# First mixer of an eight-core encoder: convolutions of the first half between the input projections

## What was changed

The tiles of x lie contiguously in a second copy (xh) made by the host and are loaded in one run per partition. The input projection is reordered: the four groups of a come first, the U groups as q = 4, 5 from weights in a buffer of their own, and the last 14 projections (LATE_ORDER) stand in one list (PLAN) with the first half's 16 convolution units, the pooling products and the first steps of the first half's LayerNorm; the second half's units follow. The copies into phases are split in two parts of positions and over two queues, SyncE's and GpSimd's. SyncE's loads of the convolution tables wait for the first tile of x. In the second layer's mixer the centre tap has three buffers in place of two, and ScalarE computes it right after the products.

```diff
+PARTS = ((0, 4 * MT), (4 * MT, M4))
-ROWS = {0: (2, 3), 5: (0, 1)}
+ROWS = {4: (2, 3), 5: (0, 1)}
-IN_ORDER += [(q, t) for t in (3, 4, 5) for q in range(4)] + [(q, t) for q in (4, 5) for t in range(6)]
+IN_ORDER += [(q, 3) for q in range(4)] + [(q, t) for q in (4, 5) for t in range(3)]
+LATE_ORDER = [(q, t) for q in (4, 5) for t in (3, 4, 5)] + [(q, t) for t in (4, 5) for q in range(4)]
+MIX_COUNT = {6: 2, 7: 2, 8: 3, 9: 3, 10: 3, 11: 3, 12: 4, 13: 4}
+PLAN = []
+for _n, (_q, _t) in enumerate(LATE_ORDER):
+    PLAN.append(("in", _q, _t))
+    for _g in (2 * _n, 2 * _n + 1) if _n < 8 else ():
+        PLAN.append(("conv", 0, _g))
+        if _g >= 2:
+            PLAN.append(("stats", 0, _g - 2))
+    if _n == 8:
+        PLAN += [("stats", 0, 14), ("stats", 0, 15), ("chain",)]
+    elif _n > 8:
+        PLAN.append(("step",))
+    _m = sum(MIX_COUNT.get(_i, 0) for _i in range(_n))
+    PLAN += [("mix", *_x) for _x in MIXES[_m:_m + MIX_COUNT.get(_n, 0)]]
+for _g in range(16):
+    PLAN.append(("conv", 1, _g))
+    if _g >= 2:
+        PLAN.append(("stats", 1, _g - 2))
+    PLAN.append(("step",))
+    if _g in (8, 9, 12, 13):
+        PLAN.append(("natural", (8, 9, 12, 13).index(_g)))
...
+        xhs.append(np.ascontiguousarray(h0.T.reshape(8, 128, NT, TT).transpose(1, 2, 0, 3).reshape(128, NT, NCH * TT)))
...
+    xh = dram("xh", [128, NT, NCH * TT], "ExternalInput")
+    x_rows = hb[:, :, :].rearrange("p c t -> p (c t)").rearrange("p (n r) -> p n r", n=NT)
+    x_tiles = x_rows.rearrange("p n (c w) -> p n c w", c=NCH)
+    w_in_late = aview(8 * T, 2, 2048)
...
+    cms = [cb2[:, 0, :], cb2[:, 1, :], gb2[:, :, :].rearrange("p s w -> p (s w)").bitcast(F32)]
...
-                    mm_group(bk, TT, 8, lambda k: w[:, k, part * 128:part * 128 + 128], lambda k: hb[:, k, a:b]).then_inc(*done(*e))
+                    mm_group(bk, TT, 8, lambda k: w[:, k, part * 128:part * 128 + 128], lambda k: x_tiles[:, t, k, :]).then_inc(*done(*e))
...
         def conv(h, g):
-            if h == 0 and g % 4 == 0:
-                pe.wait_ge(*at(f"x4{g // 4}", "all"))
+            if g % 4 == 0:
+                pe.wait_ge(*at(f"x4_sp{g // 4}", h))
+                pe.wait_ge(*at(f"x4_pool{g // 4}", h))
-            b = g % 4
+            b = next(rot) % 6 if h == 0 else g % 4
...
         def m0_conv():
+            for kind, *key in PLAN:
+                if kind == "in":
+                    m0_in([key])
+                elif kind == "conv":
+                    conv(*key)
+                elif kind == "mix":
+                    mix(*key)
+                elif kind == "stats":
+                    conv_stats(*key)
...
             def centre(j):
-                if j >= 2:
-                    act.wait_ge(*at("y", h, j - 2, 2))
-                act.activation(out=cb2[:, j % 2, 0:nh], in_=cvb[:, j, 1:nh + 1], func=AF.Identity,
+                if j >= 3:
+                    act.wait_ge(*at("y", h, j - 3, 2))
+                act.activation(out=cms[j % 3][:, 0:nh], in_=cvb[:, j, 1:nh + 1], func=AF.Identity,
...
                 if kind == "p":
                     products(j)
-                    if j < 2:
-                        centre(j)
+                    centre(j)
                 else:
                     for x in range(3):
                         bg.unit()
-                    if j + 2 < 8:
-                        centre(j + 2)
...
+                elif kind == "chain":
+                    for _ in sums:
+                        pass
+                    bg.begin(a_chain(0))
+                elif kind == "step":
+                    bg.unit()
+                elif kind == "natural":
+                    natural(0, *key)
...
+        def to_phases(j, part):
+            m0, m1 = PARTS[part]
+            pool.wait_ge(*at("a", j, (3, 5)[part]))
+            if part:
+                pool.wait_ge(*at(f"x4_pool{j}", 0))
+            for f in (2, 3):
+                for i in range(4):
+                    pool.dma_start(out=x4(4 * j + i)[32 * f:32 * f + 32, m0:m1], in_=a_row(j)[32 * i:32 * i + 32, f, m0:m1]) \
+                        .then_inc(*done(f"x4_pool{j}", part if (f, i) == (3, 3) else (part, f, i), by=16))
...
-            pool.dma_start(out=hb[:, :, t * TT:(t + 1) * TT], in_=xT[:, :, t * TT:(t + 1) * TT]).then_inc(*done(f"x{t}", "x", by=16))
+            pool.dma_start(out=x_rows[:, t], in_=xh[:, t], max_dma_last_dim=8192).then_inc(*done(f"x{t}", "x", by=16))
+        for q in (4, 5):
+            pool.dma_start(out=w_in_late[:, q - 4].rearrange("p (k m) -> p k m", k=8), in_=wA[in_groups[q]], max_dma_last_dim=4096).then_inc(*done(f"w_in{q}", by=16))
         pool.dma_start(out=poolw[:, :, :], in_=poolw_d[:, :, :]).then_inc(*done("pw", by=16))
-        load_a(A0["out0"] + 3)
+        for j in range(4):
+            to_phases(j, 0)
+        for j in range(4):
+            to_phases(j, 1)
+            load_a(A0["out0"] + j)
         m0_out()
...
+        sp.wait_ge(*at("x0", "x"))
         sp.dma_start(out=wtab[:, :], in_=wtab_d[:, :]).then_inc(*done("wtab", by=16))
...
+        for part, (m0, m1) in enumerate(PARTS):
+            for j in range(4):
+                sp.wait_ge(*at("a", j, (3, 5)[part]))
+                if part:
+                    sp.wait_ge(*at(f"x4_sp{j}", 0))
+                for f in (0, 1):
+                    for i in range(4):
+                        sp.dma_start(out=x4(4 * j + i)[32 * f:32 * f + 32, m0:m1], in_=a_row(j)[32 * i:32 * i + 32, f, m0:m1]) \
+                            .then_inc(*done(f"x4_sp{j}", part if (f, i) == (1, 3) else (part, f, i), by=16))
-        for j in range(4):
-            sp.wait_ge(*at("a", j, 5))
-            for f in range(4):
-                for i in range(4):
-                    sp.dma_start(out=x4(4 * j + i)[32 * f:32 * f + 32, :], in_=a_row(j)[32 * i:32 * i + 32, f, :]) \
-                        .then_inc(*done(f"x4{j}", "all" if (f, i) == (3, 3) else (f, i), by=16))
```

More of the change, by code:

```diff
@@ L150, in host_layout @@
     meta = f("meta_tokens")
-    xts = []
+    xts, xhs = [], []
     for b in range(x.shape[0]):
@@ L154, in host_layout @@
         xts.append(np.ascontiguousarray(h0.T.reshape(8, 128, T).transpose(1, 0, 2)))
-    return dict(pt=pt, wA=wA, wB=wB, poolw=poolw, p4=p4, wtab=wtab, ctab=ctab), xts
+        xhs.append(np.ascontiguousarray(h0.T.reshape(8, 128, NT, TT).transpose(1, 2, 0, 3).reshape(128, NT, NCH * TT)))
+    return dict(pt=pt, wA=wA, wB=wB, poolw=poolw, p4=p4, wtab=wtab, ctab=ctab), xts, xhs
 class Events:
@@ L291, in ac32 @@
     def ac32(h, g, k=1):
-        x = 2 * MH * h + MH * (g % 2)
-        return hbf[:, g // 2, x:x + k * MH]
+        x = MH * (16 * h + g)
+        return hbf[:, :, :].rearrange("p c t -> p (c t)")[:, x:x + k * MH]
     conv_regions = [hrb[:, 4 + i, T:2 * T] for i in range(4)]
@@ L319, in program @@
     zsq = zz[:, :, :, :].rearrange("p a c w -> p (a c w)").bitcast(F32).rearrange("p (c w) -> p c w", c=NCH)
-    a_order = [GA_M0IN + 5, GA_M0IN, GA_M0IN + 1, GA_M0IN + 2, GA_M0IN + 3, GA_M0IN + 4]
+    in_groups = [GA_M0IN, GA_M0IN + 1, GA_M0IN + 2, GA_M0IN + 3, GA_M0IN + 5, GA_M0IN + 4]
+    a_order = in_groups[:4]
     a_order += list(range(GA_M0OUT, GA_M0OUT + 4))
@@ L328, in program @@
     a_order += [g for h in range(2) for g in range(GA_F1UP, GA_F1UP + 22)]
-    A0 = {"in": 0, "out0": 6, ("f0", 0): 10, ("f0", 1): 32, ("m1", 0): 54, ("m1", 1): 70, ("f1", 0): 86, ("f1", 1): 108}
+    A0 = {"in": 0, "out0": 4, ("f0", 0): 8, ("f0", 1): 30, ("m1", 0): 52, ("m1", 1): 68, ("f1", 0): 84, ("f1", 1): 106}
     b_order = list(range(8)) * 2 + list(range(8, 16)) + list(range(8, 11))
@@ L409, in pool_sum_ready @@
         return ("pool_sum", g, "all")
-    def mixes_of(u):
-        return MIXES[u * 24 // 16:(u + 1) * 24 // 16]
     def tensor(pe):
@@ L473, in ln_chain, with m0_in @@
                     yield
[L475 to L479, removed]
+        def m0_in(order):
+            for q, t in order:
+                if q < 4:
+                    w = group(A0["in"] + q)
+                else:
+                    pe.wait_ge(*at(f"w_in{q}"))
+                    w = w_in_late[:, q - 4].rearrange("p (k m) -> p k m", k=8)
+                if q == 0 or (q, t) in ((4, 4), (4, 5)):
                     pe.wait_ge(*at(f"x{t}", "x"))
@@ L484, in m0_in @@
                     pe.wait_ge(*claim(bk, ("m0_ev", q, t, part)))
-                    mm_group(bk, TT, 8, lambda k: w[:, k, part * 128:part * 128 + 128], lambda k: hb[:, k, a:b]).then_inc(*done(*e))
-                group_end[A0["in"] + q] = e
+                    mm_group(bk, TT, 8, lambda k: w[:, k, part * 128:part * 128 + 128], lambda k: x_tiles[:, t, k, :]).then_inc(*done(*e))
+                if q < 4:
+                    group_end[A0["in"] + q] = e
         def conv(h, g):
-            if h == 0 and g % 4 == 0:
-                pe.wait_ge(*at(f"x4{g // 4}", "all"))
+            if g % 4 == 0:
+                pe.wait_ge(*at(f"x4_sp{g // 4}", h))
```

(101 more changed lines are left out.)

## What the kernel has to compute

```python
def mixer_ab(x, ...):                                     # layer 0
    h = x @ w_in + b_in                                   # (B, L, 1536)
    a_val, a_gate, u_b = jnp.split(h, [512, 1024], axis=-1)
    a = a_val * jax.nn.sigmoid(a_gate)
    a = dwconv(a, conv_w, conv_b)                         # width 31
    a = jax.nn.silu(layer_norm(a, n_g, n_b))
    p = multiscale_pool(u_b.reshape(bsz, length, 4, 128)) # windows 2, 4, 8, 16, mean minus token
    p = jnp.einsum("blgc,gcd->blgd", p, pool_w).reshape(bsz, length, 512) * pool_scale
    return jnp.concatenate([a, p], axis=-1) @ w_out + b_out

def mixer_c(x, ...):                                      # layer 1
    bg, cg, v = jnp.split(x @ w_in + b_in, 3, axis=-1)
    return (bg * dwconv(cg * v, conv_w, conv_b)) @ w_out + b_out   # width 3

for i in range(2):                                        # L = 16 meta tokens + 2048, D = 1024
    h = layer_norm(ALPHA * h + mixer(h), ...)
    h = layer_norm(ALPHA * h + conv_glu(h), ...)
```

## The kernel as it stood

| quantity | value |
|---|---|
| time, lowest of three runs | 1454.82 us |
| time, median of three runs | 1532.65 us |
| profiled execution, its time | 1452.78 us |
| profiled execution, span of its slowest core | 1451.2 us |
| TensorE busy with matmuls | 1380.6 us (95%) |
| VectorE busy | 953.1 us (66%) |
| ScalarE busy | 786.0 us (54%) |
| GpSimd busy | 183.6 us (13%) |
| mean DMA rate | 82 GB/s |

### Its profile

The page is one execution under the profiler, slowest core; times in us unless marked ns, Lnnn a source line. Parts: engine busy times, 40 slices in busy tenths (PEclk is TensorE's granted clock), DMA queues, the critical chain, the costliest instruction groups (busy, mean ns, idle before and its releaser), DMA issues.

```text
span 1451.2 us, 25465 instructions; the slowest of 8 cores (1446.5 to 1451.2 us)
## 1 busy us (share of the span) xinstructions
PE 1380.6 (95%) x9666; PEld 933.7 (64%) x9666; DVE 953.1 (66%) x1599; ACT 786.0 (54%) x1386; POOL 183.6 (13%) x316
## 2 busy tenths in 40 slices
PE   3999789999999999999999999999999999999996
PEld 1667456666666666666666666666666666666676
DVE  3555677887841677853278668758876417979656
ACT  1444776877720687741155246348786108676345
POOL 2000431111100111110000100001111001221100
PEclk9999999999999999999999999999999999999998
DMA  9464344744434444454424443444445454575413
GB/s 132 63 111 115 104 113 63 119 83 73 74 55 80 66 81 75 77 85 68 77 42 82 74 73 51 81 73 74 73 76 91 73 82 79 93 130 112 86 40 79
DMA packets 75429, 118.89 MB, mean 82 GB/s; under 512 B 5520, under 2 KB 38080, under 8 KB 75312
## 3 DMA queue, kind: packets, MB, share of 16 engines
q0 software_dynamic: 60720, 100.88, 42.7%
q1 hardware_dynamic: 14592, 16.38, 4.3%
HBM read 200.21 MB, written 8.39 MB: 144 GB/s over the span
## 4 chain that ended last, share of the span: by engine, by line
PE 73%; DVE 14%; ACT 6%; issue 4%; DMA 2%; POOL 1%; DVEq 0%; ACTq 0%; POOLq 0%
PE ps L434 51%; PE ps L652 16%; DVE hr L1108 3%; PE ps L693 2%; DMA hb<-xT 2%; PE ps L558 2%; DVE hr L1111 2%; PE ps L498 1%; DVE arena L1333 1%; DVE cb L1344 1%; DVE cb L1407 1%; ACT cb L979 1%; DVE zz L1072 1%; DVE arena L1417 1%; ACT gb L917 1%
## 5 line engine op out<-in xcount | busy, mean ns | idle before, releaser
L434 PE MATMUL ps<-hb,ringA 128*128 128x344 bf16 (+9 forms) x5952 | 876.0, 310 | 38.7 <-DMA hb<-xT 24.6
L434 PEld LDWEIGHTS ps<-hb,ringA 128*128 128x128 bf16 x5952 | 583.3, 98 | 326.1 <-issue 43.6
L917 ACT ACTIVATE gb<-ps,PT 128x344 bf16<-128x344 f32 (+5 forms) x264 | 144.4, 547 | 257.7 <-PE ps L434 248.5
L652 PE MATMUL ps<-arena,ringB 128*128 128x344 bf16 (+5 forms) x1584 | 231.5, 307 | 1.4 <-DVE hr L1358 0.9
L652 PEld LDWEIGHTS ps<-arena,ringB 128*128 128x128 bf16 x1584 | 153.0, 97 | 78.8 <-issue 3.0
L1465 POOL DMA_DIRECT2D ringA<-wA x130 | 93.2, 717 | 745.3 <-PE ps L434 586.4
L786 ACT ACTIVATE hb<-hr,PT 128x344 bf16<-128x344 f32 (+6 forms) x144 | 96.3, 672 | 126.6 <-DVE hr L1111 126.6
L1358 DVE SCALAR_TENSOR_TENSOR hr<-hr,DT,ps 128x344 f32<-128x344 f32 (+5 forms) x72 | 40.9, 568 | 142.8 <-PE ps L652 142.8
L1333 DVE SCALAR_TENSOR_TENSOR arena<-ps,PT,cb 128x330 bf16<-128x330 f32 (+3 forms) x180 | 94.9, 568 | 47.8 <-PE ps L434 37.6
L1344 DVE SCALAR_TENSOR_TENSOR cb<-gb,PT,cb 128x1017 f32<-128x1017 bf16 (+3 forms) x60 | 77.1, 1284 | 72.7 <-ACT cb L920 72.6
L920 ACT ACTIVATE cb<-ps,DT,PT 128x330 f32<-128x330 f32 (+3 forms) x180 | 114.1, 634 | 0.0
(11 more groups left out here) (142 smaller groups left out, 1291.3 us busy)
## 6 DMA issues: line engine op xcount, KB each, us to landing
ringA<-wA POOLq DMA_DIRECT2D x130, 512.0 KB, 5.3
ringB<-wB POOLq DMA_DIRECT2D x27, 704.0 KB, 6.6
hb<-xT POOLq DMA_DIRECT2D x6, 688.0 KB, 37.2
hr<-xT SPq DMA_DIRECT2D x2, 2064.0 KB, 8.3
hr<-xT POOLq DMA_DIRECT2D x3, 1376.0 KB, 14.6
outT<-hr SPq DMA_DIRECT2D x2, 1376.0 KB, 5.7
hb<-wB POOLq DMA_DIRECT2D x10, 256.0 KB, 7.3
hr<-hr SPq DMA_DIRECT2D x64, 32.2 KB, 2.8
```

What stands on the lines that cost most here:

```text
L434: mm = pe.matmul(ps[b][:, 0:n], lhs(k), rhs(k), start=(k == 0), stop=(k == nk - 1))
L652: mm = pe.matmul(ps[where[e]][:, 0:b - a], ringB[:, (B0[s, h] + oc) % RB, k, :], hid[:, k, a - lo:b - lo], start=(k == 0), stop=(k == NFC ...
L917: act.activation(out=gb[:, a - lo + 1:b - lo + 1], in_=ps[x][:, 0:n], func=AF.Identity, bias=pcol("ffn_b_up", l * 44 + j), scale=1.0) \
```

## Timing with the edit

Slower: a run takes 1.4% more time than it did.

The changed kernel took 1472.67 to 1476.39 us, the kernel before 1454.40 to 1454.82 us in the same series: ratio 1.0139, 95% interval 1.0122 to 1.0156. Executions in which the cores of one die ran at a lower granted clock are left out of all ratios and times here; they are why raw medians such as the 1532.65 us of before lie so much higher. The profiled execution has a span of 1471.9 us against 1451.2 us.

What follows compares the result with a forecast made beforehand. TensorE, busy 95% of the span, was taken to bound the kernel, so only its idle time counted. Terms -12 - 14 + 7 - 3 = -22 us took 1454.82 us to 1433 us, range 1414 to 1450.

Steps and rivals of the forecast that it cites:

- the start: Kernel start: TensorE waits 24.6 us for x; first weight group and tile would take about 12.4 us, so 12 us off.
- the first mixer: Between convolutions and output projection's end: TensorE's waits of 5.7, 3.3, 2.7 and 2.6 us would go, 14 us off.
- The price added: Second half's units: GpSimd's 32 phase copies, 27 us, delay the copies back that VectorE awaits at unit 8; 7 us added.
- The second mixer: Second layer's mixer: of TensorE's 6.8 us waiting on the products, the third buffer gives back 3 us.
- The strongest way to the other side: GpSimd's copies and VectorE's pooling sums hold up the units some 30 us more, eating all gains: about 1463 us.

## Afterwards

### Why the prediction was wrong

Forecast were 1433 us and a gain of 22 us; the kernel became 1.4% slower, about 20 us. The main cause is two waits that the sum did not hold, and each was shown by an edit that takes it out, wholly or for the most part. One is the phase of TensorE's bank rotation, which makes a group of the last down projection wait 11.0 us for a bank: with two banks skipped, the changed kernel went from 1.0139 to 1.0031 of the time before. The other is the copies back of the first half, queued by SyncE behind two loads of 2064 KB, for which TensorE stood still 20.4 us: with the copies put ahead of the loads it went from 1.0139 to 1.0048. With both edits it took 0.9952, a gain of about 7 us. So even without the two waits the 22 us were not there: the start gave less than half of its term, and the first mixer gave nothing.

- **The start, 12 us forecast, about 5 us measured.** The direction was right. TensorE's waits for x fell from 24.6 to 18.1 us on the slowest core of each profile and from 21.7 to 17.0 us on the mean of the eight cores; the 24.6 us that the term was taken from are the highest of the eight. The term was mis-sized at two points. The first group of weights and the first tile were to be there after 12.4 us, by the rate at which single weight groups land, but the first matmul came at 15.60 us: by 16 us the DMA engines had moved 1.84 MB, and that group and tile are 1.23 MB of it, so other transfers shared the engines; no run tests that. And 12 us taken off 24.6 us leave nothing for the late second tile that the same sentence names: it still cost 2.5 us.
- **The first mixer, 14 us forecast to be gained, 14.8 us lost from the second half's first unit to the feed-forward.** The step that failed is that the output projection "follows the last convolution at once and covers the second half's LayerNorm". The wait of 5.7 us in front of it is gone. But the projection's results go to residual adds on VectorE, which does steps of the second half's LayerNorm first: 4.6 us of waiting for that are new, and 2.7 us for the squares of the next LayerNorm stayed. With the copies put ahead of the residual loads, the bank phase restored and those loads cut to 16 of 1032 positions (the residual is left out for the others), the feed-forward's second group began at 241.5 us on the mean of the eight cores, 5.3 us earlier than in the kernel before, and the wait for x was 5.7 us shorter. So the mixer itself took as long as before: new waits of 13.4 us stand in place of the old 14.3 us. None of the 14 us came.
- **The price added, 7 us forecast, 20.4 us measured, and of another origin.** That VectorE would be held at unit 8, in the step that puts the first half back into natural order, was right. That GpSimd's 32 phase copies would hold it was wrong: eight of them took 3.9 us to issue, not the 6.7 us of the rate that I used, and GpSimd's first copies back were issued by 149 us. The rate came from four copies in a slow group; in the same trace of the kernel before, the eight copies ahead of them took 4.29 us. The holder was SyncE's queue. Splitting the phase copies moved the last of them to the end of the projections, and with them the two residual loads that may start only behind them, to 152 us, right in front of the copies back. With the copies put ahead of the loads 4.4 us of the wait were left. The prediction followed GpSimd's queue step by step and did not follow SyncE's.
- **The second mixer, 3 us forecast, about 6 us measured.** The mechanism held: 9.1 us of waits became 4.4 us, and in the kernel before the third buffer alone gave 0.9956 (0.9943 to 0.9969) of the time. I counted only the 6.8 us on the products and not the 2.3 us on the gates, and took off too little.
- **The last down projection, nothing forecast, 11.1 us lost at one point, and about 16 us won back by restoring the phase.** No step of the prediction looked beyond the code that the diff changes. TensorE's groups take their banks in turn, by one counter for the whole run. Taking the banks of the convolution units and pooling products from the common rotation shifts all later ones by 4 of 6. Skipping four banks in the kernel before, and nothing else, made the same wait of 11.0 us there. The Trainium skill ("Perfetto Trace Analysis", section "Optimizing Tensor Performance", "Matmuls") says that independent groups should rotate through different PSUM banks, so that one is emptied while the next is computed. The traces agree as far as that goes: with bank 3 the group starts at once, and with bank 1, whose reader is still behind a LayerNorm, it waits 11.0 us.
- **The strongest way to the other side** was named as GpSimd's copies and VectorE's sums holding up the units, at 1463 us. The time was higher still, and the hold-up came from a queue that it did not name.

### What to carry to other kernels

When a copy is moved later, follow each load that may start only behind it, and each small transfer that stands behind that load in the same queue: price the queue, not only the engine that issues it. When a change takes buffers from a counter that runs through the whole kernel, work out which buffers far-off stages now get, and look whether their readers are free by then; then set the counter's phase for the stage that suffers, as two skipped banks did here. Look at which wait replaces the one that a change removes, before the whole of it is counted as a gain. A loss in code that the diff leaves alone is found by setting the start times of the same work side by side in both timelines.

### What was not expected of the hardware

One wait costs more than its length: after 20.4 us without work TensorE was granted 0.52 of its clock from 170 to 180 us, and two units took 2.09 and 2.13 us in place of 1.15 us; behind the 11.0 us it was granted 0.77 of it from 1380 to 1390 us, and 64 matmuls took 11.21 us in place of 9.63 us. And while a queue is full of large loads, small copies in the other queue land late as well: 32.2 KB from GpSimd took 6.9 us in place of 1.8 us while SyncE's loads ran.
